# Conditioned hybrid decoder layer: one third of the modulations in the first stage, two thirds in the merge stage, and the projections' first weights loaded in the first stage

**Trace summary.** The page is one execution under the profiler, slowest core; times in us unless marked ns, Lnnn a source line. Parts: engine busy times, 40 slices in busy tenths (PEclk is TensorE's granted clock), DMA queues, the critical chain, the costliest instruction groups (busy, mean ns, idle before and its releaser), DMA issues.

```text
span 4116.6 us, 44576 instructions
## 1 busy us (share of the span) xinstructions
PE 3039.6 (74%) x16270; PEld 1485.0 (36%) x16270; DVE 2571.4 (62%) x6438; ACT 525.0 (13%) x1589; POOL 1088.2 (26%) x1166
## 2 busy tenths in 40 slices
PE   4996999999989666666666666666666666666665
PEld 1454999999954222222122212222212222111111
DVE  1563434444327777777777777777777777677765
ACT  1221333332001000000000000000000000000000
POOL 0321000000000233333333333333333333333332
PEclk8998999999999788888888888888888888778877
DMA  7211222212363899999999999999999999989998
GB/s 302 101 63 62 80 68 74 74 60 95 115 244 128 321 415 420 409 419 414 411 412 415 411 412 413 417 411 412 416 413 415 415 412 408 410 361 413 415 414 347
DMA packets 218029, 1277.62 MB, mean 310 GB/s; under 512 B 29035, under 2 KB 50523, under 8 KB 80667
## 3 DMA queue, kind: packets, MB, share of 16 engines
q0 software_dynamic: 152064, 1107.36, 65.5%
q1 hardware_dynamic: 65750, 167.48, 11.4%
HBM read 1236.51 MB, written 40.27 MB: 310 GB/s over the span
## 4 chain that ended last, share of the span: by engine, by line
DMA 29%; PE 23%; issue 8%; POOL 5%; DVE 2%; ACT 0%; DVEq 0%; ACTq 0%; POOLq 0%
DMA rows<-in_uv,ids 29%; PE acc_peer L1899 12%; PE ps_h_spread L1887 8%; POOL rows L1837 5%; PE ps_query L1377 2%; DVE rows L1942 2%; DMA h2T_now<-h2T_d 1%; PE ps_scores L1397 1%; DVE dots L1942 0%; PE ps_query L1385 0%; ACT qT_p L1412 0%; ACT key_scores L1412 0%; DVEq L1953 0%; ACT exp_best L1428 0%; DVE half_gates L1507 0%
## 5 line engine op out<-in xcount | busy, mean ns | idle before, releaser
L1942 DVE CUSTOM_DVE_ANT_0 rows<-rows,ps_h_spread 128x1024 f32<-128x1024 f32 x1056 | 1280.1, 1220 | 656.4 <-DMA rows<-in_uv,ids 317.0
L1837 POOL DMA_INDIRECT rows<-in_uv,ids x1056 | 992.2, 940 | 1760.8 <-PE acc_peer L1899 1485.0
L1887 PE MATMUL ps_h_spread<-h_now,ident 32*128 32x512 f32 x4224 | 736.9, 772 | 890.7 <-DVE dots L1942 881.0
L1899 PE MATMUL acc_peer<-rows,coef_spread 128*32 128x512 f32 x4224 | 778.9, 876 | 0.8 <-DVE coef_spread L1959 0.8
L1887 PEld LDWEIGHTS ps_h_spread<-h_now,ident 32*128 32x128 f32 x4224 | 187.7, 208 | 1220.3 <-DVE dots L1942 1142.7
L1899 PEld LDWEIGHTS acc_peer<-rows,coef_spread 128*32 128x32 f32 x4224 | 144.1, 144 | 605.8 <-issue 498.4
L1377 PE MATMUL ps_query<-wide,h2T_now 128*128 128x256 f32 (+1 forms) x1152 | 322.4, 408 | 26.5 <-DMA h2T_now<-h2T_d 15.9
L814 PE MATMUL conv_bank<-hi_part,w_hi 128*128 128x352 f32 x960 | 317.7, 331 | 9.2 <-DVE w_lo L807 9.2
L814 PE MATMUL conv_bank<-hi_part,w_lo 128*128 128x352 f32 x960 | 308.9, 322 | 0.0
L814 PE MATMUL conv_bank<-h_lo,w_hi 128*128 128x352 f32 x960 | 308.7, 322 | 0.0
L1377 PEld LDWEIGHTS ps_query<-wide,h2T_now 128*128 128x128 f32 (+1 forms) x1152 | 202.0, 192 | 273.7 <-issue 234.3
(11 more groups left out here) (204 smaller groups left out, 3180.8 us busy)
## 6 DMA issues: line engine op xcount, KB each, us to landing
w_raw<-in_w_units SPq DMA_DIRECT2D x56, 512.0 KB, 3.4
rows<-in_uv,ids POOLq DMA_INDIRECT x1056
wide<-in_w_ada SPq DMA_DIRECT2D x6, 2048.0 KB
w_ada<-in_w_ada SPq DMA_DIRECT2D x6, 2048.0 KB
gates_d<-gate_tanh SPq DMA_DIRECT2D x16, 528.0 KB, 2.7
gate<-gates_d SPq DMA_DIRECT2D x16, 528.0 KB, 4.1
w_qkv<-in_w_qkv SPq DMA_DIRECT2D x3, 2048.0 KB, 14.8
merged_d<-merged SPq DMA_DIRECT2D x8, 528.0 KB, 5.1
```

What stands on the lines that cost most here:

```text
L1837: nc.gpsimd.indirect_dma_start(ring[r][:], None, d["uv"], bass.IndirectOffsetOnAxis(ap=top.idsT[t % 2][:, n:n + 1], axis=0)).then_inc(land ...
L1887: mm = nc.tensor.matmul(psB[g % 2][:, c * HALF:(c + 1) * HALF], bc(ident[at:at + NS, col:col + 1], [NS, P]), h2[t % 2][at:at + NS, c * HAL ...
L1899: mm = nc.tensor.matmul(acc[NS * i:NS * i + NS, c * HALF:(c + 1) * HALF], spread[q % 4][:, i, :], ring[(G * q + i) % R][:, D + c * HALF:D ...
L1942: nc.vector.tensor_tensor_reduce(ring[r][:, 0:D], ring[r][:, 0:D], psB[g % 2][:], 1.0, 0.0, ALU.mult, ALU.add, a[q % 2][:, i:i + 1]).then_ ...
```

**Old kernel.**

- time, median of 3 runs: 4113.86 us (4111.88 to 4116.4)
- the profiled execution's own time: 4118.38 us, span 4116.6 us
- TensorE busy: 3039.6 us, 74% of the span
- VectorE busy: 2571.4 us, 62%
- ScalarE busy: 525.0 us, 13%
- GpSimd busy: 1088.2 us, 26%
- DMA: 310 GB/s over the span
- loads of `w_ada`: 12 of 2048 KB
- loads of `w_qkv`: 3 of 2048 KB, 14.8 us from issue to landing

**Task.**

```python
def trunk_layer(x, c, ...):
    mod = (jax.nn.silu(c) @ w_ada + b_ada)[:, None, :]
    sh1, sc1, gt1, sh2, sc2, gt2 = jnp.split(mod, 6, axis=-1)
    h = rms_norm(x, norm1) * (1 + sc1) + sh1
    q, k, v, u, b_gate, g_attn, g_conv = in_projection(h, w_in, q_norm, k_norm, pos)
    ...  # attn: window attention of q, k, v; conv_y: causal conv of u
    merged = jax.nn.sigmoid(g_attn) * (attn @ w_attn_o) + jax.nn.sigmoid(g_conv) * ((b_gate * conv_y) @ w_conv_o)
    x = x + gt1 * (merged @ w_out)
    h2 = rms_norm(x, norm2) * (1 + sc2) + sh2
    x = x + gt2 * peer(h2, w_peer_q, sub_keys, peer_u, peer_v)
```

**Change tried.** The first stage computes only the first four chunks, stores the padded silu of the condition to DRAM, and issues the first load of `w_qkv` behind its last load of `w_ada`; `w_qkv` has its place in memory from that stage on. The class `LateMods` computes the other eight chunks, one in each chunk of the merge stage: TensorE multiplies between the two parts and sums the groups after the second, ScalarE moves the partial sums, VectorE adds the bias, and the loads come two halves of 1 MB at a time. The loops over chunks of the merge stage are written out.

```diff
@@ mods_stage
-        RW = 4
+        NM = LateMods.FIRST
...
-            for n in range(RW):
+            for n in range(NM):
                 sp.dma_start(w[n][:], d["w_ada"][n]).then_inc(w_loaded[n], 16)
                 if n == 0:
                     sp.dma_start(fold[:], d["fold"]).then_inc(rows_loaded, 16)
-                    sp.dma_start(bias[:], d["b_ada"].partition_broadcast(NR)).then_inc(rows_loaded, 16)
-                    sp.dma_start(norms, d["norms"].partition_broadcast(NR)).then_inc(rows_loaded, 16)
+                    sp.dma_start(bias[:], d["b_ada"][0:NM * 512].partition_broadcast(NR)).then_inc(rows_loaded, 16)
+                    sp.dma_start(norm, d["norms"][0].partition_broadcast(NR)).then_inc(rows_loaded, 16)
                     sp.dma_start(ident[:], d["ident"]).then_inc(d["ident_loaded"], 16)
-            for n in range(RW, NMOD):
-                sp.wait_ge(acc_ready, n - RW + 1)
-                sp.dma_start(w[n % RW][:], d["w_ada"][n]).then_inc(w_loaded[n % RW], 16)
-            sp.wait_ge(mods_ready, 2)
-            sp.dma_start(d["modrows"], mod).then_inc(mods_stored, 16)
-            sp.wait_ge(mods_stored, 16)
+            sp.dma_start(w_qkv[:, :, 0:512], d["w_qkv"][:, :, 0:512]).then_inc(d["w_qkv_loaded"][0], 16)
+            sp.wait_ge(silu_ready, 1)
+            sp.dma_start(d["csil"], csil[:].rearrange("p k n -> p (k n)")).then_inc(mods_stored, 16)
+            sp.wait_ge(mods_ready, 1)
+            sp.dma_start(d["modrows"][:, 0:NM * 512], mod).then_inc(mods_stored, 16)
+            sp.wait_ge(mods_stored, 32)
...
-            for n in range(NMOD):
+            for n in range(NM):
                 cols = slice(n * 512, (n + 1) * 512)
                 dve.wait_ge(summed, n + 1)
                 nc.vector.tensor_tensor(mod[:, cols], total[n % 2][0:NR, :], bias[:, cols], ALU.add).then_inc(mod_added, 1)
-            dve.wait_ge(mod_added, NMOD)
-            for s, first in ((0, D), (1, 4 * D)):
-                part = mod[:, first:first + D]
-                nc.vector.scalar_tensor_tensor(part, part, 1.0, norms[:, s, :], ALU.add, ALU.mult).then_inc(mods_ready, 1)
+            dve.wait_ge(mod_added, NM)
+            part = mod[:, D:2 * D]
+            nc.vector.scalar_tensor_tensor(part, part, 1.0, norm, ALU.add, ALU.mult).then_inc(mods_ready, 1)
...
@@ qkv_stage
-        qkv_loaded = [s(f"w_qkv_loaded{c}") for c in range(3)]
+        qkv_loaded = d["w_qkv_loaded"]
...
-            load_w(0)
             for dst, col in ((g1, D), (sh1, 0)):
...
@@ new class
+class LateMods:
+    FIRST = 4
...
+        self.w = [m.sb(f"w_ada_late{b}", [P, DK // 2, 512]) for b in range(2)]
+        self.parts = m.sb("mod_parts_late", [P, 512])
...
+    def load_small(self, sp):
+        d = self.d
+        sp.dma_start(self.csil[:], d["csil"].rearrange("p (k n) -> p k n", k=DK)).then_inc(self.small_loaded, 16)
+        sp.dma_start(self.fold[:], d["fold"]).then_inc(self.small_loaded, 16)
+        sp.dma_start(self.norm[:], d["norms"][1].partition_broadcast(self.NR)).then_inc(self.small_loaded, 16)
+    def load_w(self, sp, c):
+        for b in range(2):
+            if c:
+                sp.wait_ge(self.multiplied, 2 * c - 1 + b)
+            sp.dma_start(self.w[b][:], self.d["w_ada"][self.FIRST + c, :, b * (DK // 2):(b + 1) * (DK // 2), :]).then_inc(self.w_loaded[b], 16)
+    def load_bias(self, sp, c):
+        n = self.FIRST + c
+        if c:
+            sp.wait_ge(self.added, c)
+        sp.dma_start(self.bias[:], self.d["b_ada"][n * 512:(n + 1) * 512].partition_broadcast(self.NR)).then_inc(self.bias_loaded, 16)
+    def store(self, sp, c):
+        n = self.FIRST + c
+        if self.scaled(c):
+            sp.wait_ge(self.rows_ready, n - 7)
+        sp.wait_ge(self.added, c + 1)
+        sp.dma_start(self.d["modrows"][:, n * 512:(n + 1) * 512], self.rows[c % 2][:]).then_inc(self.stored[c % 2], 16)
+    def scaled(self, c):
+        return self.FIRST + c in (8, 9)
+    def products(self, pe, c):
+        if c == 0:
+            pe.wait_ge(self.small_loaded, 48)
+        else:
+            pe.wait_ge(self.parts_ready, c)
+        for b in range(2):
+            pe.wait_ge(self.w_loaded[b], 16 * (c + 1))
+            for k in range(DK // 2):
+                mm = self.nc.tensor.matmul(self.acc[NS * k:NS * k + NS, :], self.csil[:, 4 * b + k, :], self.w[b][:, k, :], start=(b == 0), stop=(b == 1))
+            mm.then_inc(self.multiplied, 1)
+    def sum_groups(self, pe, c):
+        pe.wait_ge(self.parts_ready, c + 1)
+        if c:
+            pe.wait_ge(self.added, c)
+        self.nc.tensor.matmul(self.total[:], self.fold[:], self.parts[:], start=True, stop=True).then_inc(self.summed, 1)
+    def move_parts(self, act, c):
+        act.wait_ge(self.multiplied, 2 * c + 2)
+        if c:
+            act.wait_ge(self.summed, c)
+        self.nc.scalar.activation(self.parts[:], self.acc[:], ACT.Copy).then_inc(self.parts_ready, 1)
+    def add_bias(self, dve, c):
+        dve.wait_ge(self.summed, c + 1)
+        dve.wait_ge(self.bias_loaded, 16 * (c + 1))
+        if c >= 2:
+            dve.wait_ge(self.stored[c % 2], 16 * (c // 2))
+        rows = self.rows[c % 2]
+        self.nc.vector.tensor_tensor(rows[:], self.total[0:self.NR, :], self.bias[:], ALU.add).then_inc(self.added, 1)
+        if self.scaled(c):
+            at = (self.FIRST + c - 8) * 512
+            dve.wait_ge(self.added, c + 1)
+            self.nc.vector.scalar_tensor_tensor(rows[:], rows[:], 1.0, self.norm[:, at:at + 512], ALU.add, ALU.mult).then_inc(self.rows_ready, 1)
@@ merge_stage
...
+            late.load_small(sp)
+            late.load_w(sp, 0)
+            late.load_bias(sp, 0)
+            for c in range(DK):
+                if c + 1 < DK:
+                    w.load(sp, CONV_UNITS + 2 * c + 2, 0)
+                    sp.wait_ge(gated[0], 3 * (c + 1))
+                    sp.dma_start(th[0][:], d["gates"][0, c + 1]).then_inc(gate_loaded[0], 16)
+                    late.load_w(sp, c + 1)
+                    w.load(sp, CONV_UNITS + 2 * c + 3, 1)
+                else:
+                    sp.wait_ge(w.block_done, done(c, 0, 2))
+                    sp.dma_start(w_out, d["w_out"]).then_inc(d["w_out_loaded"], 16)
                 sp.wait_ge(merged, 3 * (c + 1))
-                sp.dma_start(d["mergedT"][:, one_of(c), :].rearrange("p a n -> p (a n)"), out[b][:]).then_inc(merged_stored[b], 16)
-            for b in range(2):
-                chunk(b, b, 0)
-            with sp.Fori(1, DK // 2 - 1) as i:
-                for b in range(2):
-                    chunk(2 * i + b, b, i)
-            chunk(DK - 2, 0, DK // 2 - 1)
-            chunk(DK - 1, 1, DK // 2 - 1, last=True)
+                if c + 1 < DK:
+                    sp.dma_start(th[1][:], d["gates"][1, c + 1]).then_inc(gate_loaded[1], 16)
+                sp.dma_start(d["mergedT"][:, c, :], out[c % 2][:]).then_inc(merged_stored[c % 2], 16)
+                late.store(sp, c)
+                if c + 1 < DK:
+                    late.load_bias(sp, c + 1)
             for b in range(2):
                 sp.wait_ge(merged_stored[b], 16 * DK // 2)
+                sp.wait_ge(late.stored[b], 16 * DK // 2)
...
-            def chunk(c, b, i):
+            for c in range(DK):
                 for p in range(MERGE_PARTS):
                     pe.wait_ge(w.lo_ready, CONV_UNITS + 2 * c + p + 1)
                     for j in range(3):
-                        if isinstance(c, int) and c == 0:
+                        if c == 0:
                             pe.wait_ge(src_lo[p], j + 1)
                         else:
                             pe.wait_ge(gated[p], 3 * (c - 1) + j + 1)
                         w.multiply(nc, banks[p][j][:, 0:CB], p, hi[p], lo[p], BLOCK_COLS[j])
-            pairs(pe, chunk)
+                    if p == 0:
+                        late.products(pe, c)
+                late.sum_groups(pe, c)
...
-            split(0)
-            turn(0, 0, 0)
-            split(1)
-            turn(0, 0, 1)
-            with act.Fori(1, DK - 1) as c:
-                turn(c, c, 0)
-                turn(c, c, 1)
-            turn(DK - 1, 0, 0)
+            for c in range(DK):
+                for p in range(MERGE_PARTS):
+                    if c == 0:
+                        split(p)
+                    if 2 * c + p + 1 < 2 * DK:
+                        turn(c, c, p)
+                late.move_parts(act, c)
...
-            chunk(0, 0, 0, first=True)
-            chunk(1, 1, 0)
-            with dve.Fori(1, DK // 2 - 1) as i:
-                for b in range(2):
-                    chunk(2 * i + b, b, i)
-            chunk(DK - 2, 0, DK // 2 - 1)
-            chunk(DK - 1, 1, DK // 2 - 1, last=True)
+            for c in range(DK):
+                chunk(c, c % 2, c // 2, first=(c == 0), last=(c == DK - 1))
+                late.add_bias(dve, c)
```

(42 more changed lines are left out.)

**Effect.** The kernel now needs 0.54% less time.

The changed kernel takes 4093.09 us (median; 4089.27 to 4095.14) against 4113.84 us for the kernel before: 20.8 us less, a ratio of 0.9946 with a 95% interval of 0.9934 to 0.9959. The same file, measured a second time in another set of runs, took 4087.73 against 4113.13 us, a ratio of 0.9941 (0.9924 to 0.9957). The gain of 21 to 25 us is larger than the 14 us that the sum gave.

The account below looks back on a forecast made before the run. The prediction took DMA to bound the first stage and TensorE the merge stage. Its terms, -42 + 25 + 3 = -14 us, gave 4100 us, range 4090 to 4111 us.

Parts of the forecast that it names:

- the sum: Whole kernel: -42 us for the first stage, +25 us for late chunks, +3 us for switching and store, -14 us together.
- the late work: Merge stage: eight chunks cost 25 us of TensorE time (23 to 31), plus some 3 us; their weights' transfer hides.
- the front: First stage and start of the projections: 39 us from eight chunks fewer and 3.2 us of `w_qkv` wait, together 42 us.
- Eight chunks at the pace of DMA: First stage: DMA sets the pace, 2.10 MB / 427 GB/s = 4.9 us a chunk, 39 us for eight.
- together 42 us: First stage: 39 us from eight chunks fewer plus the 3.2 us wait for the first `w_qkv` load.
- The early load of the projections' weights: End of first stage: first `w_qkv` load travels during last products, bias and store, removing TensorE's 3.2 us wait.
- switching between the shapes and the last store: Merge stage: some 3 us added for switching between matmul shapes and for the last rows' store at its end.
- The fall of the clock: Merge stage: late products break TensorE's stream, clock falls to 0.86, matmuls grow by 33 us, near 4133 us; slower: 0.06.

**Why the prediction was right in direction, and its gain too small.**

**The main cause, as measured.** The first stage runs at the pace of its transfers, and eight of its twelve weight chunks left it. Two kernels differ by the streaming of these eight chunks, with their tables and rows, and besides only in where the projections' weights lie in memory. One is the kernel before with the late computation added in the merge stage while the first stage still does all twelve; it took 4138.8 us. The other is the changed kernel with its first projection weights loaded in the old place; it took 4096.0 us, 42.8 us less. Adding the late work had cost 23.7 us (4138.8 us against 4115.1 us for the kernel before with the merge stage's loops written out and nothing else), and loading the projections' weights early gave 2.9 us (4096.0 against 4093.1 us), which is less than the spread of single executions. The steps add up to 4093.1 - 4115.1 = -22.0 us; against the kernel before, the changed one was 20.8 us faster and, measured a second time, 25.4 us. The forecast was -42 for the front and +28 for the late work, -14 us; the front gave more and the late work cost less.

**Eight chunks at the pace of DMA: right.** The prediction priced a chunk by 2.10 MB / 427 GB/s = 4.9 us, 39 us for eight. In the traces, from the first to the last product of the first stage passed 55.2 us with twelve chunks (13.8 to 69.0 us, the kernel before with its merge loops written out) and 16.0 us with four (11.3 to 27.3 us): 39.2 us. The Trainium skill, "DMA: Bandwidth & Descriptors", section "Bandwidth", gives 425 GB/s for its largest measured load, 16 MB issued from GpSimd; the 427 GB/s of this stage's 2 MB loads, issued by SyncE one behind the other, agree with it.

The first and last start of the products, the store of the first stage's rows and the first load of the stage behind it, with twelve chunks:

```profile
L218 PE MATMUL acc<-wide,csil x96: 592/617/1061, 13.8 to 59.7; 128*32 128x512 f32 x96
L218 PE MATMUL acc<-w_ada,csil x96: 592/617/1061, 23.5 to 69.0; 128*32 128x512 f32 x96
...
76.02 0.30 SPq L172 DMA_DIRECT2D modrows<-wide  x1
81.42 0.32 SPq L326 DMA_DIRECT2D wide<-in_x  x1
```

and with four, in the changed kernel:

```profile
L217 PE MATMUL acc<-wide,csil x32: 592/824/1063, 11.3 to 17.5; 128*32 128x512 f32 x32
L217 PE MATMUL acc<-w_ada,csil x32: 592/617/1061, 21.1 to 27.3; 128*32 128x512 f32 x32
...
31.68 0.29 SPq L172 DMA_DIRECT2D modrows<-wide  x1
34.51 0.33 SPq L325 DMA_DIRECT2D wide<-in_x  x1
```

**The front as a whole: mis-sized, 42 forecast and 50 in the traces.** The step that failed is "together 42 us", which counted the chunks and the wait for the projections' weights, and nothing else of the stage. The stage doesn't end with its last product, at about 70 us; the next one's first transfer was issued only at 81.4 us. Against the kernel with the merge loops written out, whose code is the same as before up to there, the merge stage began at 908.0 instead of 958.1 us (other traces: 957.4 and 961.8 us with twelve chunks in the first stage, 907.3 to 910.1 us for the changed kernel in either placement of its new buffer). Beside the 39.2 us: the first product started 2.5 us sooner (13.8 to 11.3 us), behind smaller tables (the bias 72 instead of 216 KB, the norm's rows 36 instead of 72 KB); between the last product and the store of the rows 2.6 us went (7.0 to 4.4 us), with one scaling of 1.2 us fewer (the other 1.4 us are not explained); from that store's issue to the next stage's first transfer 2.6 us went (5.4 to 2.8 us), with a store of 72 instead of 216 KB. That the bytes are the reason of the first and third was not tried by itself; but the first product starts at 13.8 to 14.5 us and the next stage 5.4 us behind the store in all three traces with the large tables, at 11.0 to 11.6 us and 2.8 us behind it in all five with the small ones. These 7.7 us lie on the chain in full, since the next stage waits for the stored rows: with the 39.2 us and 2.4 us of the wait for the projections' weights they make 49.3 of the 49.4 us by which the projections began earlier (95.5 to 46.1 us). The times of whole kernels give less for the front, 42.8 + 2.9 = 45.7 us; single executions spread over 4 us and more, so the two don't contradict each other.

**The early load of the projections' weights: right as a mechanism, its size known roughly.** Forecast were 3.2 us. The wait of 3.2 us for these weights is gone, and one of 0.6 us for ScalarE is left in its place. With this part alone undone a wait of 3.0 us came back and the kernel took 2.9 us longer, or 8.3 us longer than in the changed kernel's second measurement.

**The late work is paid in TensorE time: right, and slightly too dear.** Forecast were 25 us, with a bound of 23 to 31, and 3 us more for switching between the shapes and the last store. With the late work added to the kernel before, the merge stage grew from 194.5 to 219.6 us, 25.1 us, of which 23.8 us are the busy time of the late matmuls, 3.0 us a chunk; only 1.3 us are left for the rest. (The forecast's 2.8 us a chunk at full clock counted 152 records in two neighbouring stretches; the stretch from 20 to 60 us as a whole holds 148, which makes it 2.9.) Its 17 MB of weights cost nothing that can be seen: TensorE sat idle before no late matmul, and the DMA share from 1000 to 1100 us rose from 0.35 to 0.51. The switch between shapes costs little: a merge matmul follows another after 0.16 us, a late group follows a merge matmul after 0.26 us, and the first merge matmul behind a late group is followed after 0.27 us. The Trainium skill, "TensorEngine Tiling (Array Packing)", section "Key Properties", says that a change of the tiling mode drains the engine. The trace fits this, with 0.1 us more on each side of a late group; what fills that time it doesn't show.

**The fall of the clock: did not come.** The strongest way to a slower kernel was that late products break TensorE's stream and its granted clock falls in the merge stage, which would have ended near 4133 us. From 1000 to 1100 us the granted clock is 1.00 (2.4 GHz) in both kernels, and TensorE is busy for all of the 100 us: the late groups take its time without leaving it idle.

**Behind the merge stage: no effect of the change found.** In the first trace of the changed kernel the rest behind the last matmul by `w_out`, which begins the stage after the merge, took 2800.0 us against 2794.2 us before. It took 2794.1 us with the late work added and 2793.2 us with the loops written out, and in a second trace of the changed kernel itself 2794.0 us. That the new 128 KB buffer for the silu moves others in DRAM and so slows this part is not borne out: with the buffer declared behind them the kernel was once 3.8 us faster than without and once 4.9 us slower, and over all eight executions of each the medians are 4090.5 and 4090.0 us. The executions of one kernel spread over 4 to 9 us, and that is enough for a gain of 21 us in one comparison and 25 us in the other; where the spread comes from stays open. Up to the matmuls by `w_out` the change gives 1152.6 - 1127.6 = 25 us in the traces, 23 to 30 us with other pairs of them.

**To carry to other kernels.**

Work whose limit is its weights' transfer can be moved into a stage where an engine computes and DMA has room. Here it then cost little but that engine's time: price it there, at the clock of that stage (25.1 us for eight chunks, 3.1 us each, against 4.9 us of transfer). When a stage is shortened, count its two ends as well, the small tables that its first instruction waits for and the scaling and store that the next stage waits for; here they gave 7.7 us beside 39. Before explaining a few microseconds of a long stage that the change doesn't touch, look at the same stretch in other executions of the same code.

**What was not expected of the hardware.**

Four column groups at once bring nearly four times the rate for float32. The 16 records of eight products take 1.92 us together, from 948.06 us at a granted clock of 1.00; in the projections records of the same shape that stand alone start every 0.43 us, which would make 6.9 us of 16, 3.6 times as long. The same projections took from 262.3 to 266.8 us from first to last start over eight traces with the same matmuls there; the two longest have a stretch of 30 us with a granted clock of 0.89 on average where the others have 0.94 or 1.00. The part from the last matmul by `w_out` to the end, most of it the stage of gathered rows, took 2791.4 to 2800.0 us over all traces.
